# Rounded gate and softplus sums, sums two steps behind the scores, and modulation pairs moved into the chunk levels

**Profiler page.** How to read it: one execution, slowest core, us unless ns; L and a number is a source line. 1 busy time by engine, 2 the same in 40 slices (tenths; PEclk the granted TensorE clock), 3 DMA queues, 4 the chain that set the end, 5 groups by cost and what they waited for, 6 DMA issues and landing times.

```text
span 2232.4 us, 30358 instructions
## 1 busy us (share of the span) xinstructions
PE 2119.0 (95%) x11778; PEld 1670.8 (75%) x11778; DVE 1212.6 (54%) x1939; ACT 731.7 (33%) x1154; POOL 36.8 (2%) x69
## 2 busy tenths in 40 slices
PE   6999899899899988989999999998999899999999
PEld 5667674456778767868888888886777776888887
DVE  4663323246435667376666663346447556666644
ACT  4621112355324454241111123234245333222332
POOL 0001000000000000000000000000010000000000
PEclk9989998899999989999999999999999899999999
DMA  5441216762111200211222212121122012333222
GB/s 183 161 160 49 76 58 227 264 208 85 48 59 54 72 1 1 67 48 57 65 66 66 66 58 75 57 65 58 57 67 81 1 50 74 95 98 98 95 95 85
DMA packets 51395, 186.73 MB, mean 84 GB/s; under 512 B 5904, under 2 KB 5904, under 8 KB 50656
## 3 DMA queue, kind: packets, MB, share of 16 engines
q1 hardware_dynamic: 46752, 168.32, 23.0%
q0 software_dynamic: 3168, 14.18, 1.9%
q10 hardware_dynamic: 1376, 2.85, 0.3%
HBM read 182.17 MB, written 3.15 MB: 83 GB/s over the span
## 4 chain that ended last, share of the span: by engine, by line
PE 85%; DVE 9%; ACT 3%; issue 2%; DMA 1%; ACTq 0%; DVEq 0%; SPq 0%; POOLq 0%
PE psum L228 22%; PE psum L230 21%; PE psum L229 21%; PE psum L649 3%; PE psum L683 3%; PE psum L673 2%; PE psum L1790 2%; PE psum L1900 1%; DVE h_low L386 1%; PE psum L1308 1%; DVE unit_low L428 1%; PE psum L2172 1%; DMA ring<-in_w_units 1%; PE psum L661 1%; PE psum L1334 1%
## 5 line engine op out<-in xcount | busy, mean ns | idle before, releaser
L228 PE MATMUL psum<-h_high,unit_high 128*128 128x512 f32 (+1 forms) x1792 | 651.1, 363 | 15.1 <-DVE h_low L386 7.0
L230 PE MATMUL psum<-h_high,unit_low 128*128 128x512 f32 (+1 forms) x1792 | 643.2, 359 | 0.0
L229 PE MATMUL psum<-h_low,unit_high 128*128 128x512 f32 (+1 forms) x1792 | 642.2, 358 | 0.0
L228 PEld LDWEIGHTS psum<-h_high,unit_high 128*128 128x128 f32 x1792 | 338.4, 189 | 96.5 <-issue 19.7
L420 ACT CAST unit_high<-ring 128x1024 fp32r<-128x1024 f32 x194 | 203.3, 1048 | 604.7 <-PE psum L230 604.1
L428 DVE TENSOR_TENSOR unit_low<-ring,unit_high 128x1024 fp32r<-128x1024 f32 x194 | 237.0, 1222 | 261.5 <-ACT unit_high L420 261.5
L229 PEld LDWEIGHTS psum<-h_low,unit_high 128*128 128x128 f32 x1792 | 338.6, 189 | 49.8 <-issue 0.5
L230 PEld LDWEIGHTS psum<-h_high,unit_low 128*128 128x128 f32 x1792 | 338.7, 189 | 49.4
L2342 DVE TENSOR_SCALAR conv_out<-psum,parameters 128x512 f32<-128x512 f32 (+1 forms) x132 | 91.2, 719 | 171.5 <-PE psum L230 171.5
L2347 DVE SCALAR_TENSOR_TENSOR conv_out<-psum,parameters,conv_out 128x511 f32<-128x511 f32 (+1 forms) x264 | 166.4, 658 | 22.2 <-DVE conv_out L2342 1.5
L750 ACT ACTIVATE probs<-psum,neg_max 128x768 f32<-128x768 f32 (+4 forms) x136 | 98.7, 729 | 194.6 <-DVE neg_max L711 185.4
(11 more groups left out here) (380 smaller groups left out, 2560.8 us busy)
## 6 DMA issues: line engine op xcount, KB each, us to landing
ring<-in_w_units SPq DMA_DIRECT2D x317, 512.0 KB, 3.5
bias<-in_na_bias POOLq DMA_DIRECT2D x2, 1536.0 KB, 9.7
xT<-in_x ACTq DMA_DIRECT2D x4, 512.0 KB, 6.7
xT<-in_x POOLq DMA_DIRECT2D x1, 2048.0 KB, 11.4
dft<-in_dft POOLq DMA_DIRECT2D x2, 1024.0 KB, 5.2
constants_first<-in_constants_first POOLq DMA_DIRECT2D x1, 1105.0 KB, 8.7
xT<-in_ctx POOLq DMA_DIRECT2D x1, 1024.0 KB, 15.9
rope<-in_rope POOLq DMA_DIRECT2D x2, 512.0 KB, 3.9
```

The lines of the kernel that those rows point to most:

```text
L228: pe.matmul(out, lh, rh, start=first, stop=False, skip_group_check=True)
L229: pe.matmul(out, lh, rl, start=False, stop=False, skip_group_check=True)
L230: return pe.matmul(out, ll, rh, start=False, stop=last, skip_group_check=True)
```

**Timings so far.**

| what | value |
|---|---|
| runs, median (lowest to highest) | 2233.95 us (2225.21 to 2235.98) |
| the profiled execution: its own time, its span | 2234.19 us, 2232.4 us |
| mean granted TensorE clock | 0.968 |
| busy: TensorE, VectorE, ScalarE | 2119.0, 1212.6, 731.7 us |
| 180 to 258 us: span, TensorE busy, granted clock, GB/s | 78.0, 71.48, 0.93, 68 |
| 258 to 335 us | 77.0, 74.92, 1.00, 56 |
| 335 to 372 us | 37.0, 35.38, 0.77, 202 |
| 372 to 411 us | 39.0, 37.32, 1.00, 267 |
| 411 to 432 us | 21.0, 16.72, 0.67, 295 |
| 432 to 450 us | 18.0, 18.00, 0.91, 223 |
| 450 to 470 us | 20.0, 20.00, 1.00, 286 |
| 470 to 492 us | 22.0, 18.82, 1.00, 192 |
| one modulation pair (8 records) on TensorE at full clock | 0.99 to 1.00 us |
| ScalarE copy of a score tile, 128 and 512 columns | 0.271, 0.584 us |
| ScalarE rounding copy of 128x512 | 0.603 us |

**Task.**

```python
def first_block(x, ...):                    # 14 column groups of one projection
    p = rms_norm(x, norm_g) @ w_in
    ...
    x = x + concat([fox * silu(g0), stick * silu(g1), rwkv * silu(g2), lru * silu(g3)]) @ w_out

def forgetting_attention(q, k, v, log_f):   # 4 heads, 512 positions, 64 features
    cum = jnp.cumsum(log_f, axis=-1)
    logits = einsum('bhqd,bhkd->bhqk', q, k) * scale + cum_q[..., None] - cum_k[:, :, None, :]
    return einsum('bhqk,bhkd->bhqd', softmax(where(causal, logits, -inf)), v)

def stick_breaking_attention(q, k, v):
    z = einsum('bhqd,bhkd->bhqk', q, k) * scale
    log_keep = where(key_pos < q_pos, log_sigmoid(-z), 0.0)
    log_rest = cumsum(log_keep, axis=3, reverse=True) - log_keep
    att = where(mask, exp(log_sigmoid(z) + log_rest), 0.0)
    return einsum('bhqk,bhkd->bhqd', att, v)

def second_block(x, c, ctx, c_ctx, ...):    # 2 layers
    m_lat = split(silu(c) @ w_ada[li] + b_ada[li], 6)        # the modulations
    m_ctx = split(silu(c_ctx) @ w_ada[li] + b_ada[li], 6)
    h = rms_norm_2(x, g_mix[li]) * (1.0 + m_lat[1]) + m_lat[0]
    ...                                     # projection, four mixers, output, gated conv FFN
```

**Patch.** The head-row products (which add the cumulative forget gate to the logits) and the causal mask products of the forgetting attention become rounded products. The gate is kept in two copies of rows, a rounded one and what the rounding leaves out, so one product of 128 rows adds both. ScalarE and VectorE make these tables during the projections. In the stick stage the softplus is split into a rounded part (a ScalarE copy, in the middle of the next step's activations) and a rest (VectorE); the sums take two rounded products for each float32 one, and they, the differences and the exponentials run later behind the scores (sums and differences two steps, exponentials three). Each chunk group gets 8 pairs instead of 3 (one behind each of five levels of the triangular inversion), the forgetting attention has 14, the stick stage 8, one in every second step; in the ring, pairs now stand ahead of units that they stood behind. The copy of the first modulation sums moves from the start of the stick stage into the forgetting attention. The two alternating banks of the projections swap places. The tables, signals, arenas and weight layout that go with this are left out below.

```diff
 DVE_TAKES = 9
+PAIRS_BEHIND = (0, 3, 3, 1, 1, 0)
+LEVELS_WITH_PAIR = (1, 2, 3, 5, 6)
...
             unit(N_STEADY + g * PER_GROUP + r + 2)
-            if r in (2, 4, 5):
+            for _ in range(PAIRS_BEHIND[r]):
                 stream.append(("pair", pairs))
...
     return K.cst_first[rows, a:b]
+
+
+def rounded(K, name, n=0):
+
+    at = (("ident", "causal_add", "head_row").index(name) + n) * P
+    return K.cst_round[:, at:at + P]
...
                 scores=[[[(q, p[r, FK + i, PAD:PAD + kw], 0, kw),
-                          (const(K, "head_row", gate_rows)[:, h * P:h * P + P], p[gate_rows, MISC, PAD:PAD + kw], 0, kw),
-                          (const(K, "ident"), const(K, "causal_add"), t * P, P)]]],
+                          (rounded(K, "head_row", h), K.fox_gate[:, 0:kw], 0, kw),
+                          (rounded(K, "ident"), rounded(K, "causal_add"), t * P, P)]]],
                 kw=kw, tiles=range(t + 1), bias=None,
...
+    first_pass = 2 * MOD_PASS[0] - len(PAIR_AT)
+
     def pe_beside(pe, t):
-        modulation_pairs(K, pe, t < len(items))
+        modulation_pairs(K, pe, t < first_pass or first_pass + 2 <= t < len(items))
         turn(pe, t)
...
     def dve_beside(dve, t):
+        if t == first_pass:
+            dve.wait_ge(K.mods_summed.sem, 1)
+            K.mods_copied.up(dve.tensor_copy(K.mods_by_row[:, 0, :], K.ps[7][:, :]))
         normalise(dve, t)
...
         "high_ready", "low_ready", "mod_turned", "mod_copied"))
-    z = arena(K, ctx, "stick_z", [P, 2, S])
+    split_high_up, split_low_up = K.signals["stick_high"], K.signals["stick_low"]
     e = arena(K, ctx, "stick_e", [P, 2, S])
-    w = arena(K, ctx, "stick_weights", [P, 2, NT, S])
-    rooms = (RR, RR + 1, RK, RK + 1, RV, RV + 1, LX, LX + 1)
-    sp = [[p[:, rooms[b * NT + t], PAD:] for t in range(NT)] for b in range(2)]
+
+    def triangle(units, b, t):
+        unit, first = ((units[2 * b], 0), (units[2 * b + 1], 0), (units[4], 2 * P * b), (units[2 * b + 1], 3 * P))[t]
+        return p[:, unit, PAD + first:PAD + first + S - t * P]
+
+    sp = [[triangle((RR, RR + 1, RK, RK + 1, MISC), b, t) for t in range(NT)] for b in range(2)]
+    w = [[triangle((FQ, FQ + 1, FK, FK + 1, RV), b, t) for t in range(NT)] for b in range(2)]
+    z_rooms = (RV + 1, LX, LX + 1)
+
+    def z_part(n):
+        t = steps[n][1]
+        return p[:, z_rooms[n % 3], PAD + t * P:PAD + S]
+
+    places = [sum(S - j * P for j in range(t)) for t in range(NT + 1)]
+    sp_parts = arena(K, ctx, "stick_soft_parts", [P, 2, 2, places[NT]], F32R)
+    exact = arena(K, ctx, "stick_constants", [P, 4, P], F32R)
+    tri_ge, ones, ident, big = (exact[:, n, :] for n in range(4))
+
+    def sp_part(n, part):
+        h, t = steps[n]
+        return sp_parts[:, h % 2, part, places[t]:places[t + 1]]
+
     steps = [(h, t) for h in range(H) for t in reversed(range(NT))]
     part_at = {2 * n + 1: k for n, k in enumerate(TILE_ORDER[:6])}
-
-    def mixed_by(n):
-        return n % NT == 2 and n > NT
...
             h, t = steps[n]
-            pe.wait_ge(softp.sem, softp.base + n + 1)
+            pe.wait_ge(split_low_up.sem, split_low_up.base + n + 1)
             if n >= 2:
...
             bank = K.ps[2 + n % 2]
-            pe.matmul(bank[:, t * P:S], const(K, "tri_ge"), sp[h % 2][t][:, t * P:S],
-                      start=True, stop=False, skip_group_check=True)
+            for part in range(2):
+                pe.matmul(bank[:, t * P:S], tri_ge, sp_part(n, part), start=(part == 0), stop=False,
+                          skip_group_check=True)
             for j in range(t + 1, NT):
-                pe.matmul(bank[:, j * P:S], const(K, "ones"), sp[h % 2][j][:, j * P:S],
-                          start=False, stop=False, skip_group_check=True)
-            summed.up(pe.matmul(bank[:, t * P:t * P + P], const(K, "ident"), const(K, "stick_big"),
-                                start=False, stop=True, skip_group_check=True))
+                for part in range(2):
+                    pe.matmul(bank[:, j * P:S], ones, sp_part(n - (j - t), part), start=False, stop=False,
+                              skip_group_check=True)
+            summed.up(pe.matmul(bank[:, t * P:t * P + P], ident, big, start=False, stop=True, skip_group_check=True))
...
             for t in range(NT):
-                mm = pe.matmul(K.ps[4 + h % 2][r, t * P:S], v[:, t, h * HD:h * HD + HD], w[:, h % 2, t, t * P:S],
+                mm = pe.matmul(K.ps[4 + h % 2][r, t * P:S], v[:, t, h * HD:h * HD + HD], w[h % 2][t],
                                start=(t == 0), stop=(t == NT - 1), skip_group_check=True)
...
-        for n in range(len(steps) + 1):
+        for n in range(len(steps) + 2):
             if n < len(steps):
                 scores(n)
-            modulation_pairs(K, pe, 1)
+            modulation_pairs(K, pe, n % 2 == 0)
             if n == 0:
                 mods_turned.up(turn_modulations(K, pe, 0))
-            if n >= 1:
-                sums(n - 1)
-            if n % NT == 1 and n > NT:
+            if n >= 2:
+                sums(n - 2)
+            if n % NT == 3 and n > NT:
                 mix(n // NT - 1)
...
                 act.wait_ge(softp.sem, softp.base + n - 1)
-                act.wait_ge(diff.sem, diff.base + n - 1)
-            act.activation(z[:, n % 2, t * P:S], src, ACT.Identity, scale=HD ** -0.5)
-            link(act, K.act_step, act.activation(e[:, n % 2, t * P:S], src, ACT.Abs, scale=HD ** -0.5))
+            if n >= 3:
+                act.wait_ge(diff.sem, diff.base + n - 2)
+            act.activation(z_part(n), src, ACT.Identity, scale=HD ** -0.5)
+            act_abs = act.activation(e[:, n % 2, t * P:S], src, ACT.Abs, scale=HD ** -0.5)
+            if n >= 1:
+                link_later = K.act_step.up(act_abs)
+                split_soft(n - 1)
+                act.wait_ge(K.act_step.sem, link_later)
+            else:
+                link(act, K.act_step, act_abs)
             link(act, K.act_step, act.activation(e[:, n % 2, t * P:S], e[:, n % 2, t * P:S], ACT.Exp,
...
+        def split_soft(n):
+            h, t = steps[n]
+            act.wait_ge(softp.sem, softp.base + n + 1)
+            split_high_up.up(act.copy(sp_part(n, 0), sp[h % 2][t]))
+
         def weigh(n):
...
             act.wait_ge(diff.sem, diff.base + n + 1)
-            part = w[:, h % 2, t, t * P:S]
+            part = w[h % 2][t]
             weighed.up(act.activation(part, part, ACT.Exp))
...
         exp_and_log(act)
-        for n in range(len(steps) + 1):
+        for n in range(len(steps) + 3):
             if n < len(steps):
                 soft(n)
-            if n >= 1:
-                weigh(n - 1)
+            elif n == len(steps):
+                split_soft(n - 1)
+            if n >= 3:
+                weigh(n - 3)
             if n in part_at:
                 high(part_at[n])
-            if n == 3 * NT - 1:
+            if n == 3 * NT + 2:
                 act.wait_ge(put.sem, put.base + 2)
...
                 dve.wait_ge(summed.sem, summed.base + NT * (h - 1))
-            part = sp[h % 2][t][:, t * P:S]
-            link(dve, K.dve_step, dve.scalar_tensor_tensor(part, z[:, n % 2, t * P:S], 0.0,
+            part = sp[h % 2][t]
+            link(dve, K.dve_step, dve.scalar_tensor_tensor(part, z_part(n), 0.0,
                                                            e[:, n % 2, t * P:S], ALU.max, ALU.add))
-            part = sp[h % 2][t][:, t * P:t * P + P]
+            part = sp[h % 2][t][:, 0:P]
             softp.up(dve.tensor_tensor(part, part, const(K, "strict_t"), ALU.mult))
+
+        def split_rest(n):
+            h, t = steps[n]
+            dve.wait_ge(split_high_up.sem, split_high_up.base + n + 1)
+            split_low_up.up(dve.tensor_tensor(sp_part(n, 1), sp[h % 2][t], sp_part(n, 0).bitcast(F32),
+                                              ALU.subtract))
...
                 dve.wait_ge(mixed.sem, mixed.base + h - 1)
-            diff.up(dve.tensor_tensor(w[:, h % 2, t, t * P:S], z[:, n % 2, t * P:S],
+            diff.up(dve.tensor_tensor(w[h % 2][t], z_part(n),
                                       K.ps[2 + n % 2][:, t * P:S], ALU.subtract))
...
-        dve.wait_ge(K.mods_summed.sem, 1)
-        K.mods_copied.up(dve.tensor_copy(K.mods_by_row[:, 0, :], K.ps[7][:, :]))
-        for n in range(len(steps) + 1):
+        for to, name in ((tri_ge, "tri_ge"), (ones, "ones"), (ident, "ident"), (big, "stick_big")):
+            dve.tensor_copy(to, const(K, name))
+        for n in range(len(steps) + 2):
+            if 1 <= n <= len(steps):
+                split_rest(n - 1)
             if n < len(steps):
                 soft(n)
-            if n >= 1:
-                differ(n - 1)
+            if n >= 2:
+                differ(n - 2)
             if n == 1:
...
                 mods_taken.up(take_modulations(K, dve, 0))
-            if n % NT == 2 and n > NT:
-                output(n // NT - 1)
```

(41 more changed lines are left out.)

**Estimate beforehand.** TensorE was taken to bound the chunks and forgetting attention, a ScalarE-VectorE loop the stick stage. +5 - 13 - 3 = -11 us took 2234 to 2223; it predicted 2222 us, 8 times in 10 between 2210 and 2234.

**Outcome.** Faster: a run takes 1.0% less time than it did.

The changed kernel takes 2211.6 us (median of four runs, 2202.77 to 2214.86), the kernel before 2232.32 us (2225.21 to 2235.98): the ratio is 0.990, 95% interval 0.9863 to 0.9937. It is faster by 20.7 us, where 10 to 12 were forecast. The profiled execution took 2208.49 us, span 2206.7 us, 25.7 us less than the span before: 5 us more than the medians differ by, since each profile shows a single execution.

What follows compares the result with a forecast made beforehand.

Steps and rivals of the forecast that it cites:

- the stick stage, forecast at -3 us: Stick stage, 413 to 491 us: sums and pairs saved on TensorE are mostly not time; net -3 us.
- The new rounding copy joins the loop: Stick stage: ScalarE's rounding copy, some 1.7 us a head, lengthens the loop through ScalarE and VectorE to about 15.9 us.
- The sum of the stage: Stick stage: about 15.9 us a head, 64 us for four, then a longer tail of 9 us.
- The 14.6 us between the last two mixes: Stick stage, last head: its chain of 14.6 us between two mixes runs through ScalarE and VectorE.
- The ring's stall mostly vanishes: Stick stage: 10 us lost on a ring transfer meeting the reload of x mostly go, with pairs every second step.
- The forgetting attention, -13 us: 335 to 411 us, bound by TensorE: rounding -15 us, two pairs fewer -2, 4 given back; net -13 us.
- The rounding was priced at 15 us: Forgetting attention: head-row products from 14.5 to 5 us and causal ones from 8.4 to 3 when rounded, -15 us.
- The chunks, +5 us: 180 to 335 us: ten pairs moved onto nearly saturated TensorE, +10 us; two weight-split waits go, -6; net about +5.
- The danger of a low clock under a lightly loaded TensorE: Stick stage: TensorE busy only 60% falls to low clock; with ring stalls in the chunks, 2240 us; slower overall 0.08.

Runs made afterwards that it cites:

- the new lags alone: Changed kernel with float32 stick sums and modulation pairs where they were, keeping the later stick steps and rounded forgetting-attention products: 2225.77 us, ratio to the kernel before 0.9972.

**Why the direction was right and the size wrong.**

The kernel got faster by 20.7 us (2232.3 to 2211.6 us) and not by the 10 to 12 that were forecast; the time is just inside the range that was given, 2210 to 2234. In the profiled executions the forgetting attention gave 16.0 us and the stick stage 13.4, and the chunks of the recurrence cost 2.8.

**The main cause of what was missed: the stick stage, forecast at -3 us, measured at -13.4 (76.8 to 63.4 us).** A head of this stage has four steps; in each, TensorE makes scores, ScalarE copies them and makes an exponential and a logarithm, VectorE makes the softplus, TensorE sums it, VectorE subtracts, ScalarE takes a second exponential, and behind the fourth step TensorE mixes the values. Two limits stood at the same height before: a loop through ScalarE and VectorE of 15.1 us a head (measured with the old order of steps and the pairs moved away), and TensorE's own work of 15.2 us a head (measured with the new order, float32 sums and the pairs put back). The change lowered both, and the three heads after the first went from 48.6 to 41.4 us. Each half alone leaves 47.6 (about 45.3 without a stretch of low clock) or 46.0.

- *The new rounding copy joins the loop and makes a head 15.9 us, because the score copy waits for a difference, "two steps behind or not".* This step failed. The wait is there and the rounding copy did join, but the prediction overlooked what left the loop: before, ScalarE's exponential of the weights (0.3 to 0.6 us a step) waited for that same difference and stood ahead of the next score copy in ScalarE's order. Three steps behind, it runs while VectorE makes the softplus. The head measured 13.8 us. With the exponential alone put one step earlier the heads took 15.9 us and the three together 48.4 us, as before the change: the head of 15.9 us that was forecast is that of a kernel without this part of the change. So the exponential was worth 2.1 us a head; the copy cost about 0.8, an estimate from the 15.9 with it and the 15.1 of the loop without it and with the old order.
- *The sum of the stage: four heads in 64 us and a tail of 9.* If the last head is ended one step of 4.3 us behind its 512-column copy, the four heads took 57.0 us and the tail 6.4. The three heads after the first account for 6.3 of the 9.6 us of difference and the tail for 2.6. The first head, cut in the same way, took 15.6 us, close to 15.9 by luck: it is not the loop but TensorE at a granted clock of 0.51. The sum itself was loose too: 14.6 us and a copy of 1.7 are 16.3 and not 15.9, and 73 us against the measured 76.8 are -4 and not -3.
- *The 14.6 us between the last two mixes run through ScalarE and VectorE.* Only in part: the chain between those mixes also had the mix of 2.37 us, the scores of 0.85 us behind it and sums of 2.4 us on TensorE. The last interval was also the shortest; the heads took 15.4 to 17.6 us, and until 461 us, halfway through the stage's third head, the chain was TensorE's. That TensorE's work was a limit there was left out, and with it that some of its work, the pairs as it turned out, had to leave before a shorter loop could show.
- *The ring's stall mostly vanishes.* Right: the ring transfer of 10 us at the stage's start is gone from the chain. The part up to the first head's 512-column copy fell from 18.2 to 11.4 us, and with the pairs put back it took 18.7.
- *The forgetting attention, -13 us.* Measured -16.0, with terms of other sizes. The rounding was priced at 15 us; the gate and causal products went from 22.9 to 10.7 us of TensorE time, and with float32 products put back alone they took 8.4 us more and the stage was 4.4 us longer. With the pairs alone put back, it was 3.4 us longer. The two together do not make 16: about 5 us more show as clock. The kernel before ran 343 to 360 us at half the clock after a ring stall, the changed one 346 to 352 us. In these rows the granted clock is the third number from the end:

```profile
343.00:360.00 17.00, 17.00 (x44) 6.04 (x44) 2.73 (x5) 3.58 (x9) 0.00 (x0) 0.50 0.44 149
```

```profile
346.00:352.00 6.00, 6.00 (x20) 1.92 (x17) 1.69 (x2) 1.89 (x4) 0.00 (x0) 0.50 0.61 223
```

At half speed 17 us lose about 8.5 and 6 us about 3, so some 5 us of the 16 are clock (an estimate from those stretches). Why the low stretch was shorter was not tested alone; it may be the execution and not the change, as four executions with the same code in this stage took 58.5 to 62.9 us. Some 3 us of the 16 stay open.
- *The chunks, +5 us.* Measured +2.8 us: the two waits of 2.9 us for a weight split are gone, and with the pairs put back the forgetting attention began 3.8 us earlier. The size is not sure to better than 2 or 3 us, as two kernels with the pairs put back, equal up to there, reached it at 335.9 and 338.4 us.
- *The danger of a low clock under a lightly loaded TensorE.* TensorE was busy 89% of the stage, not 60%, and the low clock came all the same, at the stage's start. From 400.2 to 411.6 us the granted clock was 0.51 and the chain was TensorE's; the row shows the stretch around it.

```profile
399.00:425.00 26.00, 24.06 (x89) 12.35 (x90) 12.61 (x37) 17.33 (x42) 1.83 (x2) 0.67 0.74 269
```

From 411 to 470 us it was 0.84 to 0.91; a mix there took 3.87 us instead of 2.37, which the loop hid. With the exponentials a step earlier the low clock was in the chain: the mixes took 4.28 and 4.53 us.

What the parts are worth in the whole kernel: with the pairs put back the ratio to the kernel before is 0.997 instead of 0.990, with the gate in float32 0.995, with the exponentials a step earlier 0.995. With the stick sums in float32 it is 0.991, the same within the interval: the rounded sums gave nothing that can be measured here. These losses add up to more than the whole gain of 1%, as happens where lowering one limit pays only with the other lowered too.

**What to carry to other kernels.**

In a loop between two in-order engines, list what stands in each engine's order between the wait and the work that the other engine needs next; an operation with slack that sits there costs its full length each turn, and moving it one step later can be worth more than making the arithmetic cheaper. When the busiest engine and a loop of waits between other engines are equally long, lowering one shows little; lower both, and test each with the other already lowered. Price a move of transfers at the stage where they stall, not by their compute time.

**What was not expected of the hardware.**

The low clock came back after short pauses in some executions and not in others. At the start of the forgetting attention TensorE was busy 4.95 of 6 us in the kernel before and 4.11 of 6 in the changed one, and the granted clock fell to 0.50 behind that; with the new lags alone it was busy 3.90 of 6 us and the clock stayed at 1.00. A kernel's own time varies with it: five executions whose code is the same up to the forgetting attention reached it at 339.66, 339.98, 339.80, 347.66 and 346.40 us. Over the first 339 us the first three had a granted clock of 0.97 and the two late ones 0.94 and 0.95. The Trainium skill, "TensorE: Matmul & The Clock Gate", section "What's actually happening", says that the low state is the default and that activity releases it, with only the two levels of 1.2 and 2.4 GHz; the rows agree, as stretches inside a stage read 0.50 or 1.00 and the values between them are averages.

The step from one product to the next is shorter than the mean of a record says. Two pieces of the chain of the changed kernel with its stick sums in float32 (start, length, what): a float32 product of 512 columns, in two records (L983, the scores), and a rounded one of 512 columns, in one (L231, the output projection behind the stage).

```profile
421.42 1.05 PE psum L983 x2
...
461.54 0.23 PE psum L231
```

The rounded one moves the chain by 0.23 us, though its records last 0.39 us, since they overlap; the float32 one moves it by 1.05 us, 4.6 times as much. The Trainium skill, "FP8 and Floating Point Precision", section "TensorE Precision Notes", counts four passes for a true float32 product; the trace is near that and somewhat above it. For cost on TensorE, take the step from start to start and not the mean record.
